# The triangular inverse of a chunked scan on 32x32 tiles up to blocks of 16, with VectorE transposes and one joining level

**Profiler page.** How to read it: one execution, slowest core, us unless ns; L and a number is a source line. 1 busy time by engine, 2 the same in 40 slices (tenths; PEclk the granted TensorE clock), 3 DMA queues, 4 the chain that set the end, 5 groups by cost and what they waited for, 6 DMA issues and landing times.

```text
span 2720.9 us, 51616 instructions
## 1 busy us (share of the span) xinstructions
PE 2497.1 (92%) x22056; PEld 1706.8 (63%) x22056; DVE 1275.3 (47%) x2865; ACT 598.1 (22%) x1349; POOL 508.4 (19%) x418
## 2 busy tenths in 40 slices
PE   8999999999999999998899988899998988777777
PEld 6688786476886853444677888888866533333333
DVE  2873310037732101146447444444128667777765
ACT  1243000013330000114333444332002111111111
POOL 0000000000000000000012555430003455544552
PEclk9999999999999999999999999999999988988999
DMA  5333343344233335423453111003348999999997
GB/s 186 150 121 124 129 152 152 133 166 155 106 124 139 148 151 212 171 93 124 155 196 83 25 26 34 18 14 122 124 170 329 414 418 421 421 421 422 422 421 308
DMA packets 91234, 523.81 MB, mean 193 GB/s; under 512 B 39728, under 2 KB 39728, under 8 KB 43440
## 3 DMA queue, kind: packets, MB, share of 16 engines
q0 software_dynamic: 39360, 277.51, 25.0%
q1 hardware_dynamic: 51696, 243.80, 24.1%
HBM read 511.85 MB, written 9.44 MB: 192 GB/s over the span
## 4 chain that ended last, share of the span: by engine, by line
PE 70%; DVE 10%; DMA 10%; issue 3%; PEld 3%; ACT 2%; DVEq 1%; POOL 1%; ACTq 0%; PEldq 0%; SPq 0%; POOLq 0%
PE psum L523 35%; PE psum L1597 25%; DMA mem<-weights,mem 9%; PE psum L2055 5%; DVE mem L2924 4%; PEld psum L1597 3%; PE psum L765 2%; PE psum L539 1%; DVE mem L2431 1%; PE psum L2027 1%; DVEq L2552 1%; PE psum L1607 1%; POOL mem L3068 1%; DMA mem<-weights 0%; DVE mem L2568 0%
## 5 line engine op out<-in xcount | busy, mean ns | idle before, releaser
L523 PE MATMUL psum<-mem 128*128 128x256 f32 (+10 forms) x4248 | 954.8, 397 | 7.5 <-DVE mem L1079 3.3
L1597 PE MATMUL psum<-mem 64*64 64x64 f32 (+5 forms) x16032 | 899.8, 258 | 60.8 <-issue 25.6
L1597 PEld LDWEIGHTS psum<-mem 64*64 64x64 f32 (+2 forms) x16032 | 708.6, 144 | 251.3 <-issue 168.0
L523 PEld LDWEIGHTS psum<-mem 128*128 128x128 f32 (+5 forms) x4248 | 692.0, 182 | 262.6 <-issue 168.2
L2055 PE MATMUL psum<-mem 128*128 128x512 f32 x1024 | 497.7, 644 | 123.5 <-ACT mem L2395 121.3
L2055 PEld LDWEIGHTS psum<-mem 128*128 128x128 f32 x1024 | 206.5, 206 | 408.1 <-issue 246.0
L3068 POOL DMA_INDIRECT mem<-weights,mem x256 | 320.3, 1251 | 525.1 <-PE psum L2055 261.2
L2924 DVE CUSTOM_DVE_ANT_0 mem<-mem 128x1024 f32<-128x1024 f32 x256 | 307.4, 1224 | 139.8 <-DMA mem<-weights,mem 133.1
L2431 DVE TENSOR_TENSOR mem<-psum,mem 128x512 f32<-128x512 f32 (+1 forms) x193 | 130.6, 683 | 266.9 <-PE psum L1597 240.4
L2974 POOL TENSOR_TENSOR mem<-mem 128x512 f32<-128x512 f32 (+2 forms) x132 | 168.7, 1294 | 201.0 <-DVEq L2677 150.8
L2431 DVE TENSOR_TENSOR mem<-mem 128x512 f32<-128x512 f32 (+7 forms) x211 | 136.6, 655 | 89.2 <-ACTq L2163 67.5
(11 more groups left out here) (244 smaller groups left out, 1304.7 us busy)
## 6 DMA issues: line engine op xcount, KB each, us to landing
mem<-weights SPq DMA_DIRECT2D x100, 2048.0 KB, 7.4
rates_dram<-mem POOLq DMA_DIRECT2D x16, 512.0 KB, 4.9
mem<-rates_dram SPq DMA_DIRECT2D x32, 256.0 KB, 4.5
mem<-weights SPq DMA_DIRECT2D x7, 1024.0 KB, 6.8
mem<-weights SPq DMA_DIRECT2D x2, 2176.0 KB
mem<-weights,mem POOLq DMA_INDIRECT x256, 27.4
mem<-weights SPq DMA_DIRECT2D x2, 1536.0 KB, 8.2
mem<-weights SPq DMA_DIRECT2D x2, 1152.0 KB
```

What stands on the lines that cost most here:

```text
L523: ins = pe.matmul(out, lhsT, rhs, start=start, stop=stop, skip_group_check=skip)
L1597: ins = pe.matmul(out, lhsT, rhs, start=start, stop=stop, skip_group_check=skip)
```

**Timings so far.**

| what | value |
|---|---|
| time, median of 3 | 2724.05 us (2721.91 to 2724.41) |
| profiled execution, span | 2720.9 us |
| TensorE matmul busy | 2497.1 us (92%), 22056 records |
| TensorE weight load busy | 1706.8 us (63%) |
| VectorE busy | 1275.3 us (47%) |
| ScalarE busy | 598.1 us (22%) |
| GpSimd busy | 508.4 us (19%) |
| chain that ended last, TensorE's share | 70% |
| of it line 1597 (all products of the scan) | 25% |

**Computes.**

```python
def wkv_scan(s0, scan_in):
    def step(s, inp):
        w, kk, a, k, v, r = inp
        sa = jnp.einsum('dbhij,dbhj->dbhi', s, kk)
        s = s * w[..., None, :] - sa[..., :, None] * (kk * a)[..., None, :] + v[..., :, None] * k[..., None, :]
        return s, jnp.einsum('dbhij,dbhj->dbhi', s, r)
    return lax.scan(step, s0, scan_in)
```

**Patch.** The inverse of the two 32x32 diagonal blocks of each matrix is built in five levels (blocks of 1 to 16) with products of 32x32 tiles, four for each pair and direction. The block inverses and their transposes live in `Db`, `DbT` and `ARb`, of half the columns; each transpose is made by VectorE from SBUF (`v.transpose`) and no longer by a product. One joining level then forms the off-diagonal 32x32 block (`cross_full`, `cross_ready`), and VectorE copies the lower diagonal block into `DTm`, which now keeps each head on its own half. GpSimd's first mask and ScalarE's swapping copies are gone. `uncorrected` writes its result on the head's own half, `corrected_values` reads it there.

```diff
-                        last = tile(b[d], d, c, head, 1, 0, half_of(DTm), half_of(U0))
+                        last = tile(b[d], d, c, head, 0, 0, half_of(DTm), half_of(U0))
...
+        def block_products(bank, d, c, lhsT, rhs, block=(0, 1), crossed=0, at=0):
+            for head in range(2):
+                for n in block:
+                    rows_ = block_rows(head, n)
+                    last = mm(bank[block_rows(head, n ^ crossed), at + 32 * c:at + 32 * c + 32],
+                              lhsT(rows_, n, d, c), rhs(rows_, n, d, c), True, True, skip=True)
+            return last
...
             with pe.Fori(0, LEVELS - 1) as j:
                 for d in range(2):
-                    pe.wait_ge(inverse_ready.sem, j * 2 + ((2 * LEVELS - 2) * h + d + 1))
+                    pe.wait_ge(inverse_ready.sem, j * 2 + (2 * LEVELS * h + d + 1))
                     pe.sem_inc(pe_step, 1)
                     for c in range(8):
-                        for head in range(2):
-                            last = tile(left[d], d, c, head, 0, 1, half_of(LT), half_of(Dm))
+                        last = block_products(left[d], d, c, block_in(LT, 0), block_of(Db))
                     last.then_inc(left_full.sem, 1)
...
                     for c in range(8):
-                        for head in range(2):
-                            one = tile(products[d][0], d, c, head, 1, 0, half_of(DTm), half_of(ARm))
-                            two = tile(products[d][1], d, c, head, 1, 1, half_of(ARm), half_of(DTm))
-                    one.then_inc(inverse_full.sem, 1)
-                    two.then_inc(inverseT_full.sem, 1)
+                        last = block_products(products[d][0], d, c, block_of(DbT), block_of(ARb))
+                    last.then_inc(inverse_full.sem, 1)
+            for d in range(2):
+                pe.wait_ge(*inverse_ready.at(h, 2 * LEVELS - 2 + d))
+                for c in range(8):
+                    last = block_products(products[d][1], d, c, block_in(LT, 1), block_of(Db), (1 - lower(d),), 1)
+                last.then_inc(cross_full.sem, 1)
+            for d in range(2):
+                pe.wait_ge(*cross_ready.at(h, d))
+                pe.wait_ge(*inverseT_ready[d].at(h, LEVELS - 1))
+                for c in range(8):
+                    block_products(products[d][1], d, c, block_of(ARb), block_of(DbT), (lower(d),), 1, at=256)
+                    last = block_products(products[d][1], d, c, block_of(Db), block_unit, (lower(d),), 0, at=256)
+                last.then_inc(cross_full.sem, 1)
...
-        def first_transposed(h, d):
-            act.wait_ge(*inverse_begun.at(h, d))
-            half = slice(512 * d, 512 * d + 512)
-            A(DTm[64:128, half], ARm[0:64, half], ACT.Copy)
-            A(DTm[0:64, half], ARm[64:128, half], ACT.Copy)
-            act.drain().then_inc(inverseT_ready[d].sem, 1)
...
+                for d in range(2):
+                    if j:
+                        v.wait_ge(*inverse_ready.at(h, 2 * j + d))
+                    v.transpose(DbT[:, d, :, :], Db[:, d, :, :])
+                    v.drain().then_inc(inverseT_ready[d].sem, 1)
                 between(j)
+            for d in range(2):
+                for head in range(2):
+                    rows_ = slice(64 * head + 32 * (1 - lower(d)), 64 * head + 32 * (1 - lower(d)) + 32)
+                    at = 32 * (1 - lower(d))
+                    v.tensor_copy(ch2(DTm)[rows_, d, :, at:at + 32], DbT[rows_, d, :, :])
+                v.drain().then_inc(inverseT_ready[d].sem, 1)
```

More of the change, by code:

```diff
@@ L88 @@
 CON2 = [("acos", 64), ("asin", 64), ("id2", 64), ("onesbd", 128), ("strict", 128), ("incl", 128),
-        ("level", 6 * 128), ("iota16", 16), ("heads", 4)]
+        ("level", 5 * 64), ("spare", 448), ("iota16", 16), ("heads", 4)]
 VEC2 = [("norm1", 8), ("norm2", 8), ("b_mod", 32), ("c", 16), ("q_norm", 64), ("k_norm", 64), ("lam", 256),
@@ L148, in constants2 @@
     levels = []
-    for m in (1, 2, 4, 8, 16, 32):
+    for m in (1, 2, 4, 8, 16):
         same = (s[:, None] // (2 * m) == s[None, :] // (2 * m)) & (s[:, None] // m != s[None, :] // m)
-        levels.append(before & same[:, None, :])
-    put("level", -1.0 * np.tile(np.stack([m | np.eye(64, dtype=bool)[:, None, :] for m in levels], 1), (2, 1, 1, 1)))
+        level = before & same[:, None, :] | np.eye(64, dtype=bool)[:, None, :]
+        levels.append(np.concatenate([level[:32, :, :32], level[32:, :, 32:]], 0))
+    put("level", -1.0 * np.tile(np.stack(levels, 1), (2, 1, 1, 1)))
     put("iota16", np.tile(np.arange(16), (P, 1)))
@@ L1389, in build_program @@
     _, _, _, r2, Pm, Qm, Km, nU, Rm, ARm, U0, Dm, DTm, VT_TOK, Kt, Qt, Apk, LT, St, Ark, Arq = Z
-    P_AT, LEVELS = slots_at + 4 * 1024, 6
+    P_AT, LEVELS = slots_at + 4 * 1024, 5
     rates_in = [sb2(2 * RATES, slots_at).rearrange("p (s n) -> p s n", s=2), rates_odd.rearrange("p (s n) -> p s n", s=2)]
@@ L1417, in ch2, with blocks, lower @@
         return ap.rearrange("p (d c n) -> p d c n", d=2, c=8)
+    Db, DbT, ARb = (ap.rearrange("p (d c n) -> p d c n", d=2, c=8) for ap in (Dm[:, 0:512], Dm[:, 512:1024], ARm[:, 0:512]))
+    def blocks(bank):
+        return bank[:, 0:256].rearrange("p (c n) -> p c n", c=8)
+    def lower(d):
+        return 1 - d
     gsig2 = sb2(2048, rtop[0] - 4096).rearrange("p (c t) -> p c t", c=DC)
@@ L1508, in build_program @@
     left_full, left_ready = signal("left_full", 2 * LEVELS), signal("left_ready", 2 * LEVELS - 2)
[L1509 to L1512, removed]
+    inverse_full, inverse_ready = signal("inverse_full", 2 * LEVELS - 2), signal("inverse_ready", 2 * LEVELS)
+    inverseT_ready = [signal(f"inverseT_ready{d}", LEVELS + 1) for d in range(2)]
+    cross_full, cross_ready = signal("cross_full", 4), signal("cross_ready", 4)
     u0_ready, u_ready = signal("u0_ready", 2), signal("u_ready", 2)
@@ L1811, in corrected_values @@
             for d in range(2):
-                pe.wait_ge(*inverse_done.at(h, d))
+                pe.wait_ge(*cross_ready.at(h, 2 + d))
+                pe.wait_ge(*inverseT_ready[d].at(h, LEVELS))
                 pe.wait_ge(*u0_ready.at(h, d))
@@ L1899, in uncorrected @@
                 for head in range(2):
-                    tile(b[1], 1, c, head, 0, 1, half_of(Pm), half_of(St), c == 0, False)
-                    last = tile(b[0], 0, c, head, 1, 1, half_of(Apk), half_of(VT_TOK), c == 0, False)
+                    tile(b[1], 1, c, head, 0, 0, half_of(Pm), half_of(St), c == 0, False)
+                    last = tile(b[0], 0, c, head, 1, 0, half_of(Apk), half_of(VT_TOK), c == 0, False)
             pe.wait_ge(*intra_ready.at(h, 1))
@@ L1905, in uncorrected, with block_rows, block_of, block_in @@
                 for head in range(2):
-                    first = tile(b[0], 0, c, head, 0, 1, half_of(Pm), half_of(St), False, True)
-                    last = tile(b[1], 1, c, head, 1, 1, half_of(Apk), half_of(VT_TOK), False, True)
+                    first = tile(b[0], 0, c, head, 0, 0, half_of(Pm), half_of(St), False, True)
+                    last = tile(b[1], 1, c, head, 1, 0, half_of(Apk), half_of(VT_TOK), False, True)
             first.then_inc(act_ring.full, 1)
             last.then_inc(act_ring.full, 1)
+        def block_rows(head, block):
+            return slice(64 * head + 32 * block, 64 * head + 32 * block + 32)
+        def block_of(buf):
+            return lambda rows_, block, d, c: buf[rows_, d, c, :]
+        def block_in(buf, side):
+            return lambda rows_, block, d, c: ch2(buf)[rows_, d, c, 32 * (block ^ side):32 * (block ^ side) + 32]
+        def block_unit(rows_, block, d, c):
+            return C2["id2"][rows_, 32 * block:32 * block + 32]
+        def block_products(bank, d, c, lhsT, rhs, block=(0, 1), crossed=0, at=0):
[5 more added lines that the diff above has]
+            return last
         def first_left(h, d, left):
@@ L1913, in first_left @@
             for c in range(8):
-                for head in range(2):
-                    last = tile(left[d], d, c, head, 0, 0, half_of(LT), lambda side, d, c: C2["id2"][64 * side:64 * side + 64, :])
+                last = block_products(left[d], d, c, block_in(LT, 0), block_unit)
             last.then_inc(left_full.sem, 1)
@@ L1929, in inverse @@
                     pe.wait_ge(left_ready.sem, j * 2 + ((2 * LEVELS - 2) * h + d + 1))
-                    pe.wait_ge(inverseT_ready[d].sem, j + ((LEVELS - 1) * h + 1))
+                    pe.wait_ge(inverseT_ready[d].sem, j + ((LEVELS + 1) * h + 1))
                     pe.sem_inc(pe_step, 1)
                     for c in range(8):
-                        for head in range(2):
-                            one = tile(products[d][0], d, c, head, 1, 0, half_of(DTm), half_of(ARm))
-                            two = tile(products[d][1], d, c, head, 1, 1, half_of(ARm), half_of(DTm))
-                    one.then_inc(inverse_full.sem, 1)
-                    two.then_inc(inverseT_full.sem, 1)
```

(48 more changed lines are left out.)

**Effect.** Change in run time: +0.38%.

The changed kernel is slower: 2736.45 us (median of 6 runs, 2733.25 to 2742.39) against 2726.09 us for the kernel before in the same runs. The ratio is 1.0038, with a 95% interval of 1.0024 to 1.0052, so the loss is 0.2% to 0.5%, about 10 us. The prediction was 2688 us with a range up to 2722 us. The runs of the experiments were taken beside 19 runs of the kernel before, whose median is 2728.34 us; their ratios go by that.

A forecast was written before the change was run, and what follows sets the result against it. TensorE, busy 36.4 of 41 us a scan step, was taken as the bound: -4.4 + 4.5 - 1.9 - 1.5 = -3.3 us a step, -27 us; at the chain's limit about -75 us. Taken: some -36 us, 2688 us, range 2645 to 2722 us.

The forecast's parts named there:

- a level on 32x32 tiles: Scan's inverse: a remaining level stays at 4.1 to 4.4 us if issue bounds it, about 3.0 us if the chain does.
- The case that was taken as likely: Scan: at 31 ns a product, -3.3 us a step, -27 us; a case near this was taken, some -36 us.
- the joining level at 3.5 to 4.5 us a step: Scan's inverse: joining adds 96 products and two more round trips through ScalarE, 3.5 to 4.5 us a step.
- the corrected values, written to the head's own half: Scan: corrected values run beside the value transposes in four tiles instead of two, -1.9 us a step.
- wait 1.5 us less in each of eight steps for the U0 evacuation: Scan: ScalarE's four swapping copies of 0.63 us go; TensorE waits 2.51 us behind them, so -1.5 us a step.
- Its strongest way to a slower kernel: Scan: 32x32 products cost more than 64x64, say 45 ns, adding 75 us, ending near 2770 us; slower given 0.09.

**Why the prediction was wrong.**

**The main cause.** TensorE runs out of instructions in the scan. The change writes out 160 more products in each of eight steps (the first left products 64 instead of 32, the loop body 128 instead of 96, and 96 for the joining level). At four instructions a product these are 20 more blocks of 256 instructions, and the scan's fetches went from 58 to 78 packets of 16 KB. Outside the repeated passes of the loop two fetches started 3.3 to 7.5 us apart, 3.9 us in the median. With the loop over the levels written out, the same work with 48 more blocks, the kernel took 2852.7 us instead of 2736.45 us, and TensorE's unexplained waits in the scan went from 90.6 to 177.1 us. With 32 written-out products (half a block) less in each step it took 2721.66 us, with 64 (a whole block) less 2712.04 us. The kernel before took 2726.09 us beside the changed kernel and 2728.34 us beside these three. The change saves time in the loop's repeated passes and pays it back, and more, in code that runs once.

The sum closes in the trace. The intervals between fetches that are over 8 us are the loop repeating itself, one in each step: before, eight of them make 149.7 us, after, eight make 89.9 us, so the loop gives 59.8 us. The other intervals were 49 with a mean of 4.27 us and are 69 with a mean of 4.12 us: 209.0 us and 284.4 us, so the rest costs 75.4 us. That is +15.6 us, of the scan's +17.6 us in this pair of traces (+10 us in the medians). The two kernels with fewer written-out products differ from the changed one in the same place: with half a block less in each step the other intervals are 65 and 272.7 us, with a whole block less 61 and 257.6 us, while the eight long ones stay at 87.0 and 88.1 us.

The Trainium skill, "Runtime: NRT & Kernel Launch", section "Instruction fetch mechanics", says that instructions are refilled in 16 KiB blocks of 256. The traces agree: packets of 16 KB, with the loop written out one for every 127 matmul records and as many loads. The same section holds the cost of crossing a block to be mostly hidden. Here it isn't: with the loop written out TensorE stood for 1.7 to 1.95 us of each block's 3.6 to 3.9 us in the second step's inverse, and for 177.1 us in 491 us of scan; the measurement decides.

**Point by point.**

- The prediction put a level on 32x32 tiles between 3.0 us (hand-overs bound it) and 4.4 us (instruction issue bounds it). For the repeated passes this held: 3.27 us at full clock, 3.99 us at half, down from about 4.4 us. A small product costs 22.8 ns in the loop. The first pass, whose instructions are new, took 7.9 us in the second step. The case that was taken as likely, 31 ns for any product, was too dear for looped ones and too cheap for those written out.
- It put the joining level at 3.5 to 4.5 us a step. From the end of the last level's copy (1587.35 us) to the end of the last joined copy (1591.77 us) it took 4.4 us in the second step, and 1.5 us of that TensorE stood for instructions. The size was right, the reason in part not: 32 transposing products, about 1 us at 31 ns each, were worth nearly 2 us a step, as leaving them out saved 15 us over eight steps.
- It let the corrected values, written to the head's own half and so run in four tiles, save 1.9 us a step. This step failed. That move alone, in the kernel before, measured 2727.2 us against 2728.34 us, ratio 0.9998 (0.9985 to 1.0011): nothing. Over the scan TensorE was busy for 6 us less, and its waits for nothing that the profile shows ("issue") were 12.6 us more. The 62 ns of a two-tile product is the same time as a written-out product's share of a block (about 3.9 us over 64), so two limits lay on top of each other and only the array's was seen.
- It let TensorE wait 1.5 us less in each of eight steps for the U0 evacuation once ScalarE's swapping copies are gone, 12 us in all. The wait did fall, from 10.2 to 2.3 us over the scan, 7.9 us: only four steps of the kernel before had it. The gain didn't reach the total, as the waits put down to "issue" rose from 24.5 to 90.6 us.
- Its strongest way to a slower kernel was a 32x32 product that costs more than a 64x64 one. The kernel became slower although in the loop they cost less, 22.8 ns against 31 ns. The sum counted products and hand-overs and put the fetching of 20 new blocks at nothing; that missing term is the step that failed. In the traces the stretches outside the loop's repeated passes cost 75.4 us more than before, against 59.8 us that the loop gave. The page of the kernel before had a sign of it. Its line for the products on line 1597 has 60.8 us of idle time ahead of them, of which 25.6 us are put down to "issue":

```profile
L1597 PE MATMUL psum<-mem 64*64 64x64 f32 (+5 forms) x16032 | 899.8, 258 | 60.8 <-issue 25.6
```

**What stays open.** The granted clock. Over the scan its mean fell from 0.98 to 0.82. With the loop written out it was 0.65, and there the 80 intervals between fetches at half clock have a median of 3.8 us, the 28 at full clock 3.9 us, so where blocks bound the time the clock costs little. Elsewhere it does cost. Where the loop repeats, a pass at half clock was 0.7 us longer; of the 89.9 us of looping 23.3 us lie at half clock, which makes about 4 us as an estimate (0.72 of 3.99 us). Behind the loop of the second step 28 matmul records of 64x128 products took 3.3 us at half clock, where 26 took 1.6 us at full clock in the kernel before. How much the clock cost in all was not tried on its own, so a part of the 75.4 us may be its price. In the step that was looked at the gap came first and the low clock after it. The Trainium skill, "TensorE: Matmul & The Clock Gate", section "What's actually happening", names just these two levels, 1.2 and 2.4 GHz, and says that the idle array is the throttled one; these traces agree: the clock stands at 0.50 or 1.00, a window with a value between them is a mean over a change, and the fall to 0.50 that was looked at lies in a window with 0.11 us of work in 2 us.

**What to carry to other kernels.**

Count the instructions that run once, not only the work. For code on TensorE that is written out, a product of four instructions has a floor of about 60 ns here (64 to a block, about 3.8 us a block); more tiles at once or smaller tiles gave nothing below it, and splitting a product in two costs a second share. The repeated passes of a loop are free of it, so small tiles pay inside a loop, and single large products, or copies by an idle engine, pay outside it: with 64 written-out products less a step, the same change turned from 0.4% slower into 0.6% faster.

When "issue" grows in the list of TensorE's waits and the records between two gaps number 126 to 128, compare the packets of the instruction queue.

**What the runs showed that was not expected.**

- Blocks of 256 instructions came no faster than one in 3.2 us in any run; the median interval was 3.8 us with the loop written out. That is 16 KB in 3.8 us, 4.3 GB/s, while the DMA engines are otherwise nearly idle (9% share). A packet itself took about 1.1 us (1.7% of 16 engines' 491 us, over 126 packets); what fills the rest of the interval no run shows.
- Few records in a window are no sign of missing instructions. From 1591 to 1595 us of the changed kernel TensorE is busy for 2.00 of 2.00 us in each window with 43 and 34 records, where a window of looped small products has 192. Nearly all of these are 64x128 products at a granted clock of 0.50.
- Less waiting is no full measure of what a change in the code's length is worth. With 32 written-out products less in each step the kernel took 15 us less, while the waits put down to "issue" were 90.4 us instead of 90.6 us.
- 32x32 float32 products with four tiles at work took 22.8 ns at full clock in the loop, less than the 31 ns of 64x64 ones. VectorE's transpose of 128x256 took 445 ns.
